# v rows fetched as four slots of 32 tokens, sixteen row buffers in the last expert pass, and fetch steps dealt differently over the stages

**Profile.** The page is one execution under the profiler, slowest core; times in us unless marked ns, Lnnn a source line. Parts: engine busy times, 40 slices in busy tenths (PEclk is TensorE's granted clock), DMA queues, the critical chain, the costliest instruction groups (busy, mean ns, idle before and its releaser), DMA issues.

```text
span 4227.3 us, 53050 instructions
## 1 busy us (share of the span) xinstructions
PE 2838.2 (67%) x21551; PEld 1654.3 (39%) x21551; DVE 2143.2 (51%) x5532; ACT 535.1 (13%) x1236; POOL 1760.9 (42%) x1738
## 2 busy tenths in 40 slices
PE   5878688587985466656777657867889424544555
PEld 1767565365653222214433336535566300000000
DVE  4352575755234966456532276566523686444431
ACT  0231121411101000021100102031110200000000
POOL 1000324344322366664654242434432266666663
PEclk9989799699997688777988879969999767776778
DMA  8506657555774899986899675755667389999996
GB/s 319 200 5 237 180 205 285 190 201 201 259 263 169 314 335 340 337 316 240 303 348 355 235 202 202 259 196 184 206 251 254 130 275 313 327 329 333 332 325 242
DMA packets 346467, 1077.41 MB, mean 255 GB/s; under 512 B 30466, under 2 KB 34696, under 8 KB 346096
## 3 DMA queue, kind: packets, MB, share of 16 engines
q0 software_dynamic: 231168, 829.37, 56.8%
q1 hardware_dynamic: 115056, 244.66, 16.0%
HBM read 1070.24 MB, written 3.67 MB: 254 GB/s over the span
## 4 chain that ended last, share of the span: by engine, by line
PE 35%; DMA 27%; DVE 19%; POOL 11%; issue 6%; ACT 2%; SPq 0%; DVEq 0%; ACTq 0%; POOLq 0%
DMA arena<-in_peer_v,arena 21%; PE ps L2143 11%; POOL arena L2013 9%; PE ps L579 5%; DVE arena L2065 5%; PE ps L1562 3%; PE ps L1575 2%; PE ps L1588 2%; DMA arena<-in_peer_u,arena 2%; PE ps L1671 2%; DMA ring<-in_w_mod 2%; DMA ring<-in_w_in 2%; PE ps L1252 1%; DVE arena L1857 1%; POOL arena L677 1%
## 5 line engine op out<-in xcount | busy, mean ns | idle before, releaser
L2143 PE MATMUL ps<-arena 128*32 128x512 f32 x3072 | 1015.9, 734 | 809.1 <-DMA arena<-in_peer_v,arena 786.4
L2065 DVE CUSTOM_DVE_ANT_1 arena<-arena,hT 128x1024 f32<-128x1024 f32 x768 | 930.0, 1222 | 755.7 <-DMA arena<-in_peer_u,arena 747.9
L2013 POOL DMA_INDIRECT arena<-in_peer_u,arena x768 | 807.6, 1052 | 946.4 <-DVE arena L2065 579.5
L2013 POOL DMA_INDIRECT arena<-in_peer_v,arena x768 | 832.1, 1083 | 875.8 <-PE ps L2143 547.0
L2143 PEld LDWEIGHTS ps<-arena 128*32 128x32 f32 x3072 | 159.7, 121 | 1566.8 <-issue 812.5
L579 PE MATMUL ps<-hT,ring 128*128 128x256 f32 (+1 forms) x2496 | 463.8, 346 | 90.8 <-DVE arena L603 81.6
L579 PEld LDWEIGHTS ps<-hT,ring 128*128 128x128 f32 x2496 | 399.7, 202 | 170.1 <-DVE arena L603 84.4
L1562 PE MATMUL ps<-hT,ring 128*128 128x128 f32 (+1 forms) x1536 | 263.0, 332 | 6.2 <-DMA ring<-in_w_in 5.6
L1562 PEld LDWEIGHTS ps<-hT,ring 128*128 128x128 f32 x1536 | 234.6, 193 | 49.0 <-issue 22.5
L1575 PE MATMUL ps<-arena,ring 128*128 128x128 f32 (+1 forms) x768 | 132.3, 333 | 3.4 <-DMA ring<-in_w_br 3.4
L1575 PEld LDWEIGHTS ps<-arena,ring 128*128 128x128 f32 x768 | 118.2, 195 | 24.4 <-issue 11.2
(11 more groups left out here) (340 smaller groups left out, 3549.0 us busy)
## 6 DMA issues: line engine op xcount, KB each, us to landing
ring<-in_w_in SPq DMA_DIRECT2D x60, 2048.0 KB, 11.6
ring<-in_w_mod SPq DMA_DIRECT2D x24, 2048.0 KB, 9.8
ring<-in_w_br SPq DMA_DIRECT2D x12, 2048.0 KB, 10.4
ring<-in_w_out SPq DMA_DIRECT2D x8, 2048.0 KB, 8.0
ring<-in_peer_wq SPq DMA_DIRECT2D x8, 2048.0 KB, 9.0
arena<-in_peer_u,arena POOLq DMA_INDIRECT x768, 6.3
arena<-in_peer_v,arena POOLq DMA_INDIRECT x768, 6.0
ring<-in_w_in SPq DMA_DIRECT2D x4, 1536.0 KB, 12.4
```

The costliest lines, as they stand in the source:

```text
L2013: pool.indirect_dma_start(rowbuf[i % NB], None, v_rows if which else u_rows, bass.IndirectOffsetOnAxis(ap=offset, axis=0))\
L2065: nc.vector.tensor_tensor_reduce(row, row, tile_cols(hT, t), 1.0, 0.0, ALU.mult, ALU.add, row_dot[t][:, k:k + 1]).then_inc(sem("u_used"), 1)
L2143: ins = nc.tensor.matmul(row_acc[c][32 * g:32 * g + 32, :], strip[n % 2][:, g, 28 - 4 * i:60 - 4 * i], rows[g][:, 512 * c:512 * (c + 1)], ...
```

**Timings so far.**

| what | value |
|---|---|
| time, median of three | 4223.61 us (4205.41 to 4237.29) |
| the profiled execution's own time | 4229.06 us |
| its span | 4227.3 us |
| granted TensorE clock, mean | 0.829 |
| busy: TensorE, VectorE, ScalarE, GpSimd | 67%, 51%, 13%, 42% |
| moved by DMA | 1077.41 MB, 255 GB/s over the span |
| the last stage, expert rows alone | 3336 to 4227 us |

**Task.**

```python
def peer(h, wq, keys, u, v):          # per token: 8 heads x 16 of 16384 experts
    q = (xb @ wq).reshape(n, PEER_HEADS, 2, PEER_DK // 2)
    s = jnp.einsum('nhpd,hpkd->nhpk', q, keys)
    ts, ti = lax.top_k(s, PEER_TOPK)
    cand, cidx = sums and numbers of all pairs of the two halves
    fs, fpos = lax.top_k(cand, PEER_TOPK)
    eidx = ...                        # (n, 128): the experts of a token
    g = softmax(fs)
    act = gelu(einsum('nkd,nd->nk', u[eidx], xb)) * g
    return einsum('nk,nkd->nd', act, v[eidx])

def trunk_layer(x, mod, p, ctx):
    t, new_ctx = token_mix(layer_norm(x) * (1 + sc_a) + sh_a, p, ctx)
    x = layer_norm(ALPHA * x + gt_a * t, ...)
    f = peer(layer_norm(x) * (1 + sc_f) + sh_f, ...)
    return layer_norm(ALPHA * x + gt_f * f, ...), new_ctx
```

**Modification.** Three things change together.

1. **v fetches.** Expert numbers and weights are turned on ScalarE by `quarter_turned`: 16 copies of 32 partitions x 8 columns for 32 slots. The column of a fetch then holds four slots of 32 tokens. The strip is 32 columns per fetch, written whole (weight times a 32x32 identity, constant `eye`), PSUM rows come out in token order, and the copy-out, the `unmix` matmuls, their semaphores and the clearing of the strip are gone. The rows of a pass end after `END` = last quad + 4 steps instead of + 8. The arena shrinks by 256 columns.
2. **Buffers.** `ROWBUF` becomes per pass: 16 for the last sample pass, the others as before. Buffers 8 to 15 lie at the arena's start, over what the mix has done with (`hrow` tells so); a buffer's landing semaphore is shared by all passes, with `fetched_into` counting.
3. **RIDE.** In a sample mix the projection takes steps 0 to 82 (62 before), retention 82 to 90, preparation 90 to 96, scan 96 to 128 (76 to 116), merge from 128 (116). In a prompt mix modulation takes 0 to 32 (24), projection 32 to 146 (24 to 130), retention 146 to 164, preparation 164 to 176, scan 176 to 222 (160 to 206), merge from 222 (206).

```diff
-ROWBUF = {"p": 6, "s": 8}
+ROWBUF = {("p", 0): 6, ("s", 0): 8, ("p", 1): 6, ("s", 1): 16}
...
-RIDE = {"s": {"mod": (0, 0, 10), "proj": (0, 62, 39), "ret": (62, 70, 2), "prep": (70, 76, 3), "scan": (76, 116, 24),
-              "merge": (116, 180, 60)},
-        "p": {"mod": (0, 24, 10), "proj": (24, 130, 39), "ret": (130, 146, 2), "prep": (146, 160, 3), "scan": (160, 206, 12),
-              "merge": (206, 318, 60)}}
+RIDE = {"s": {"mod": (0, 0, 10), "proj": (0, 82, 39), "ret": (82, 90, 2), "prep": (90, 96, 3), "scan": (96, 128, 24),
+              "merge": (128, 180, 60)},
+        "p": {"mod": (0, 32, 10), "proj": (32, 146, 39), "ret": (146, 164, 2), "prep": (164, 176, 3), "scan": (176, 222, 12),
+              "merge": (222, 318, 60)}}
...
-            strip = [area(STRIP + 256 * b, 256, r="p (g x) -> p g x", g=4) for b in range(2)]
-            BUF = STRIP + 512
-            rowbuf = [arena[:, BUF + D * b:BUF + D * (b + 1)] for b in range(NB)]
+            strip = [area(STRIP + P * b, P, r="p (g x) -> p g x", g=4) for b in range(2)]
+            BUF = STRIP + 256
+            rowbuf = [arena[:, BUF + D * b:BUF + D * (b + 1)] if b < OWN else area(D * (b - OWN), D) for b in range(NB)]
...
-                for q in range(h0 // 2, (h0 + nh) // 2):
-                    cols = slice(32 * q, 32 * q + 32)
-                    nc.vector.transpose(row_noT[t][:, cols], row_no[t][:, cols]).then_inc(sem("no_T"), 1)
...
-            END = quad_at(nt - 1, 31) + 8
+            END = quad_at(nt - 1, 31) + 4
...
+            def fetched_into(b):
+
+                return sum(len(range(b, 2 * P * TILES[m[0]], ROWBUF[m])) for m in MIXES[:nth_of(tag, l)] if b < ROWBUF[m])
+
...
-                per = [len(range(b, 2 * NROW, NB)) for b in range(NB)]
-                eng.wait_ge(sem(f"row_in_{tag}{i % NB}"), 16 * (per[i % NB] * l + i // NB + 1))
+                eng.wait_ge(sem(f"row_in{i % NB}"), 16 * (fetched_into(i % NB) + i // NB + 1))
...
+                        elif i >= OWN:
+                            pool.wait_ge(sem("hrow"), at("hrow", 2 * nt))
                         pool.indirect_dma_start(rowbuf[i % NB], None, v_rows if which else u_rows,
                                                 bass.IndirectOffsetOnAxis(ap=offset, axis=0))\
-                            .then_inc(sem(f"row_in_{tag}{i % NB}"), 16)
+                            .then_inc(sem(f"row_in{i % NB}"), 16)
...
-                    dve.wait_ge(sem("sum_in"), at("sum_in", t + 1))
+                    dve.wait_ge(sem("v_used"), at("v_used", 32 * (t + 1)))
...
-                    if v == 40:
-                        for b in range(2):
-                            nc.vector.memset(strip[b], 0.0).then_inc(sem("strip_clear"), 1)
                     for t in range(nt):
-                        for q in range(4):
-                            if v == start_at(t, q) - 3:
-
-                                cols = slice(32 * q, 32 * q + 32)
-                                dve.wait_ge(sem("row_w"), at("row_w", 8 * t + 2 * q + 2))
-                                link(nc.vector.transpose(row_wT[t][:, cols], row_dot[t][:, cols]))
...
-                                else:
-                                    dve.wait_ge(sem("strip_clear"), 2 * (nth_of(tag, l) + 1))
                                 q, i = divmod(n, 8)
+                                if i == 0:
+                                    dve.wait_ge(sem("w_T"), at("w_T", 4 * t + q + 1))
                                 w = row_wT[t][:, 32 * q:32 * q + 32].rearrange("p (c i) -> p c i", c=4)[:, :, i:i + 1]
-                                nc.vector.tensor_tensor(strip[n % 2][:, :, 28:32], w.to_broadcast([P, 4, 4]),
-                                                        K("block").rearrange("p (o g) -> p o g", o=1).to_broadcast([P, 4, 4]),
+                                nc.vector.tensor_tensor(strip[n % 2], w.to_broadcast([P, 4, 32]),
+                                                        K("eye").rearrange("p (o j) -> p o j", o=1).to_broadcast([P, 4, 32]),
                                                         ALU.mult).then_inc(sem("strip"), 1)
-                        if v == quad_at(t, 31) + 5:
+                        if v == quad_at(t, 31) + 2:
...
+
+                def quarter_turned(dst, src, q):
+                    cols = slice(32 * q, 32 * q + 32)
+                    for g in range(4):
+                        for j in range(4):
+                            ins = nc.scalar.activation(dst[32 * j:32 * j + 32, 32 * q + 8 * g:32 * q + 8 * g + 8],
+                                                       src[32 * g:32 * g + 32, cols].rearrange("p (m j) -> p j m", j=4)[:, j, :],
+                                                       ACT.Copy)
+                    return ins
...
+                            act.wait_ge(sem("chosen"), at("chosen", x + 1))
+                            t, h0, nh = units[x]
+                            for q in range(h0 // 2, (h0 + nh) // 2):
+                                quarter_turned(row_noT[t], row_no[t], q).then_inc(sem("no_T"), 1)
...
-                        if v == quad_at(t, 31) + 1:
-                            act.wait_ge(sem("v_used"), at("v_used", 32 * (t + 1)))
-                            if tag == "p":
-                                act.wait_ge(sem("u_used"), at("u_used", NROW))
-                            if t:
-                                act.wait_ge(sem("peer_res"), at("peer_res", 2 * t))
-                            for c in range(2):
-                                nc.scalar.activation(sums[c], row_acc[c][:, :], ACT.Copy).then_inc(sem("sum_out"), 1)
+                        for q in range(4):
+                            if v == start_at(t, q) - 4:
+                                act.wait_ge(sem("row_w"), at("row_w", 8 * t + 2 * q + 2))
+                                quarter_turned(row_wT[t], row_dot[t], q).then_inc(sem("w_T"), 1)
...
-                                                               strip[n % 2][:, g, 28 - 4 * i:60 - 4 * i],
+                                                               strip[n % 2][:, g, :],
...
-                        if v == quad_at(t, 31) + 3:
-                            pe.wait_ge(sem("sum_out"), at("sum_out", 2 * t + 2))
-                            for c in range(2):
-                                for g in range(4):
-                                    ins = nc.tensor.matmul(row_acc[c][32 * g:32 * g + 32, :], unmix[:, g, :], sums[c],
-                                                           start=True, stop=True, tile_position=(0, 32 * g))
-                            ins.then_inc(sem("sum_in"), 1)
```

More of the change, by code:

```diff
@@ L198, in build @@
         ring = sb("ring", [P, 2, RING])
[L199 removed]
+        arena = sb("arena", [P, 28416])
         modT = sb("modT", [P, 32, NSEQ])
```

15 lines of the change are left out of this document (6 added, 9 removed).

**Outcome.** The edit saved 2.5% of the run time.

The changed kernel takes 4116.57 us (median of 4 runs, 4108.94 to 4119.57), the kernel before 4221.3 (4 runs beside them): a ratio of 0.9749, with 95% between 0.971 and 0.9789. It is 2.5% faster. The profiled execution took 4116.25 us, against 4229.06 before: 113 us less.

A forecast was written before the change was run, and what follows sets the result against it. It took the last pass to be bound by a loop of waits, a latency, at 1.60 us a fetch. 4229 - 111 (last pass) + 2 (sample mixes) + 0 (second prompt mix) = 4120 us, range 4065 to 4185.

The forecast's parts named there:

- The mechanism that it gave the most weight: Last pass: sixteen buffers break the fetch loop, GpSimd or full engines then bind at 1.30 to 1.42 us; chance 0.65.
- head start: Last pass, first part: 16 fetches instead of 8 out ahead at its end, 8 x 1.38 = 11 us less later.
- 96 fetches after: Last pass, 3462 to 3621 us: 159 us becomes about 140, by GpSimd's busy time and issue gaps; -19.
- 302 fetches: Last pass, steady part, 3621 to 4103 us: 482 us becomes 417 at 1.38 us a fetch; -65.
- v alone: Last pass, 4103 to 4190 us: 54 v fetches fall from 87 us to 71; -16.
- above 10 us: Last pass: expected sign that fetches take above 10 us to land, in place of 6.3.
- The loop of 12.6 us: Last pass: v fetch, landing, matmuls, next issues; eight fetches a round with eight buffers (1.60 us each), sixteen with sixteen (0.79).
- longer queue, up to +3: Last pass, its end: the last landing finds a longer queue, costing up to 3 us.
- the steps dealt anew: Sample mix: projection +22, scan -13, merge -10, sum -1 us; second prompt mix: sum 0.
- The fourth rival's half: Sample mixes: added projection steps cost 4.7 us each, +142 in both; half of that gives 4190 us; chance 0.06.
- ScalarE's turns: ScalarE turning numbers and weights: 165 us in all, delaying its evictions by +2 us a mix, between 0 and +27.
- the second rival: Last pass: a rate ceiling of about 358 GB/s, 1.46 us a fetch, gives -80 and 4151 us (4130 to 4180); chance 0.2.

The follow-up runs named there:

- half the bytes: Changed kernel with each last-pass fetch bringing 2 KB rows instead of 4 KB, VectorE multiplying 512 columns instead of 1024; 4069.2 us, one timed execution.
- the five profiled executions with the new deal: Changed kernel with sixteen, eight, twelve or ten last-pass buffers, or half the bytes: 4116.57, 4262.6, 4110.18, 4137.73, 4069.2 us.
- both runs with the old deal: Changed kernel with the old RIDE in both kinds of mix, 4080.68 us, and with it in the sample mixes only, 4090.21 us.
- three late deals: Changed kernel, sample-mix projection cut to 46 steps: 4081.51 us; same with old prompt-mix deal: 4079.3; cut to 43, merge from 72, old prompt-mix deal: 4175.28.

**Why the prediction was right, and where it was not.**

The forecast of 4120 held: 4116.6. The mechanism that it gave the most weight is shown: sixteen buffers alone bring 3.3%, without them the change costs 0.7%, GpSimd's waits for TensorE are gone. But that the time came out 3 us from the forecast is luck. Two errors nearly cancel: the last pass gained 38 us more than forecast, and the mixes before it took 37 us more than in the kernel before, 35 more than the +2 of the forecast.

| part | forecast | measured |
|---|---|---|
| last pass in all | -111 | -149 |
| its start to the first dense stretch | 0, and -11 of head start | -17 |
| 96 fetches after | -19 | -22 |
| 302 fetches | -65 | -89 |
| v alone | -16 | -21 |
| after it | 0 | 0 |
| sample mixes, both | +2 | +32 |
| second prompt mix | 0 | -2 |
| first prompt mix | not named | +7 |

- **The steady part** was mis-sized by its price: 1.38 us a fetch, from stretches of 5 and 6 us in the earlier trace rows, where GpSimd's own 1.30 from the earlier trace rows was the other candidate. 1.30 is right, and half the bytes show why: the DMA engines aren't the bound. Landing times "above 10 us" were wrong there for the same reason (6.58 us in the chain): a queue grows only behind the resource that is short. They came true in the last 66 us of v rows alone, where the issue at 1.22 us outruns the engines' 1.30 and the median is 10.2; the forecast's "longer queue, up to +3" at the last landing belongs here, and the stretch after the last issue took no longer than before.
- **Buffers in between.** The loop of 12.6 us, carrying ten fetches, gives 1.26 us, below the issue's 1.30; measured are 1.33. (The expectation of that run counted another round, 10.8 us for eight fetches, 1.35.) Twelve reach the bound.
- **The first part** was not "nothing". The first v fetch may go out when VectorE has used the buffer of eight u steps earlier than before, and a u step takes 126/48 = 2.6 us here, not the 1.38 of the forecast's head start; this makes 21. Rows of the timeline, first of the kernel before: the residual of the riding rows, then the first v fetch.

```profile
3314.40 0.69 DVE L2039 TENSOR_TENSOR arena<-ps,gate 128x512 f32<-128x512 f32 x1 [30.18 <-PE ps L2152]
...
3437.49 0.97 POOL L2013 DMA_INDIRECT arena<-in_peer_v,arena  x1 [0.30 <-issue]
```

  The same two of the kernel after:

```profile
3338.91 0.69 DVE L2040 TENSOR_TENSOR arena<-ps,gate 128x512 f32<-128x512 f32 x1 [12.48 <-PE ps L2143]
...
3441.10 1.83 POOL L2014 DMA_INDIRECT arena<-in_peer_v,arena  x1 [2.35 <-DVE arena L2066]
```

  From the one to the other it is 123.1 us before and 102.2 after; with the buffers alone 102.3 (3297.38 to 3399.66). Besides, the residual comes 34 us ahead of the mix's end instead of 21, while VectorE waits 12.48 us there and not 30.18: some 13 us of the last pass's gain are only steps of the pass that are now done before the mix's end. The old deal with new fetches has 30 us, the buffers alone 21, so it goes with the form of the fetches; that the missing unscrambling does it is argued from the releaser alone. Both together let the first v fetch go out 68 us after the mix's end instead of 102; the table's second line shows 17 of these 34, since the next stretch begins 41 us after that fetch and not 25.
- **The sample mixes** failed at the step "the steps dealt anew". It priced twenty more steps in projection at +22 by what they add to each engine, less what idle time hides; the earlier trace rows give 294 us, the kernel after 361, of which the old deal with the new fetches has 308: 53 us, 2.7 a step. The prices measured between the deals: projection 2.5 us a step from 46 to 62 steps (268 to 308 us) and 2.7 up to 82 (361); scan 2.5 to 2.8 (201, 221, 232 us for 32, 40, 44 steps), merge 2.0 (229 to 276 for 24 steps), and 3.8 for the 32 beyond. Scan and merge gave back 18 and 24 us where 13 and 10 had stood: the forecast had a scan step at 1.6 us. The fourth rival's half, 2.35 a step, is near the price that came about, but its 4190 us halves what scan and merge give back too; net of all they gave back, the mix grew by 26 us. How much of that is the deal's: the five profiled executions with the new deal have 894 and 917 us, the four with the old one (the kernel before, the buffers alone, both runs with the old deal) 873 to 887 and 895 to 911, 880 and 903 on average. So the deal costs some 14 us in each mix, and the +26 and +6 of the one profile hold scatter besides.
- **ScalarE's turns** were sized well (163.3 us), and their effect, +2 a mix, is not settled. With the old deal in both, the first sample mix is 887 and 886 us with the new fetches and 875 and 873 with the old; the second is 897 and 911 against 909 and 895. A cost in the first mix is possible; the timed medians (0.9641 and 0.9668) show none.
- **The prompt mix**: modulation 146 us (forecast 132), projection 417 (423), retention 55 (53), preparation 36 (45), scan 162 (156), merge 279 (289). Modulation was off the most, by 14 us; the sum is unchanged, as forecast.
- **The rate's ceiling**, the second rival, fell. The last pass holds 403 GB/s over 393 us, a slice of the page 409. The Trainium skill, "DMA: Bandwidth & Descriptors", section Bandwidth, says that about 358 GB/s of the HBM side bind; the same section says that this is what each core gets when both cores of the HBM domain stream, and it has 425 GB/s for one core alone. The kernel runs on one core, so the prediction applied a figure for two; the 403 GB/s fit the figure for one core. No run here has a second core streaming.

The changed kernel is therefore not the best of its parts: with the old deal it takes 4080.68 us, 0.9641 of the time before, and none of the three late deals beats that.

**Open.** What the greater part of a step's price in a sample mix is, since by the estimate above the engines' own work makes 0.85 us of it. Waits for rows that land late, in engines that work in order, would look like this. In the kernel after VectorE waits 58.9 us in projection for u rows, 28.7 before, and TensorE 36.1 for v rows, 16.0 before. No run took these waits away alone, so this stays an argument. The first prompt mix's +7 is of no edit that can be seen: its length was 444 to 453 us over all profiled runs.

**What to carry to other kernels.**

When a row of buffers is reused group by group, find the round (issue, landing, use) in the chain of waits and divide it by the fetches it carries; buffers help until this falls below the next bound, here GpSimd's issue, and ten buffers brought most of it. Price work that is moved between stages by the difference that moving the same work makes elsewhere in the trace, not by each engine's idle time. And where two changes come together, run each alone: here one gave 3.3%, the other took part of it back.

**What the runs showed of the hardware.**

- GpSimd issues an indirect fetch of 128 rows of 4 KB every 1.24 us undisturbed (0.94 and 0.30), 1.30 on average over the steady part of the last pass, where some issues take longer than 0.94 us, up to 1.99. Half the bytes took as long: 274 fetches in 360 us, and 277 whole ones.
- At that pace one core reads 403 GB/s, up to 409 over 103 us, at a DMA share of 1.02 and with landing times of 6.58 us, hardly more than at 329 GB/s (6.22 and 6.48). Issued every 1.22 us, the fetches are still moved at 403 GB/s, and the landing times rise to 10.2 us.
- Half the rows at the same pace use a share of 0.71, not 0.51: 2 KB pieces are less efficient here, 200 GB/s at 0.71.
